# Cumulative sums of log decays stored by head in DRAM, and a head's rows loaded in 4 KB pieces

**Trace summary.** One profiled execution on the slowest core, in us unless ns is written; L12 is line 12 of the kernel. 1 busy time (PEld: TensorE's weight loads), 2 busy tenths in 40 slices (PEclk: granted clock), 3 DMA queues, 4 the chain that ended last, 5 costly groups with the idle time before them and its releaser, 6 DMA issues. The chain is left out here.

```text
span 733.8 us, 11419 instructions; the slowest of 8 cores (702.1 to 733.8 us)
## 1 busy us (share of the span) xinstructions
PE 627.6 (86%) x4434; PEld 385.5 (53%) x4434; DVE 416.7 (57%) x870; ACT 274.8 (37%) x458; POOL 182.7 (25%) x301
## 2 busy tenths in 40 slices
PE   0796989999999886489899998989898999879865
PEld 0464226954678433235446566575665746556522
DVE  3367369997343205428557588584975848543222
ACT  4255223382434105233424444345443444413220
POOL 0102000270100003251452715336163360311000
PEclk9879569899999997789899999979998999979989
DMA  8998024738300432571642615154160330405550
GB/s 262 308 301 276 18 77 102 225 117 289 114 2 1 164 97 64 58 223 19 120 160 61 226 20 127 36 63 114 23 131 25 63 87 3 142 33 172 173 199 30
DMA packets 36854, 86.72 MB, mean 118 GB/s; under 512 B 11608, under 2 KB 21312, under 8 KB 30528
## 3 DMA queue, kind: packets, MB, share of 16 engines
q1 hardware_dynamic: 36800, 85.99, 41.6%
HBM read 84.88 MB, written 1.09 MB: 117 GB/s over the span
## 5 line engine op out<-in xcount | busy, mean ns | idle before, releaser
L113 PE MATMUL ps<-g_h_hi,g_w_hi 128*128 128x512 f16 (+2 forms) x368 | 135.9, 375 | 27.7 <-ACT g_late L1276 13.5
L114 PE MATMUL ps<-g_h_lo,g_w_hi 128*128 128x512 f16 (+2 forms) x368 | 135.7, 375 | 0.0
L115 PE MATMUL ps<-g_h_hi,g_w_lo 128*128 128x512 f16 (+2 forms) x368 | 135.2, 373 | 0.0
L113 PEld LDWEIGHTS ps<-g_h_hi,g_w_hi 128*128 128x128 f16 (+1 forms) x368 | 38.1, 103 | 66.4 <-issue 34.2
L115 PEld LDWEIGHTS ps<-g_h_hi,g_w_lo 128*128 128x128 bf16 (+1 forms) x368 | 38.3, 104 | 40.7 <-issue 9.1
L1052 DVE TENSOR_TENSOR g_w_lo<-g_w,g_w_hi 128x1024 bf16<-128x1024 f32 x15 | 23.5, 1570 | 61.2 <-ACT g_w_hi L1232 61.2
L1216 ACT ACTIVATE c_n_sb<-ps,c_s_neg 128x128 f32<-128x128 f32 x56 | 20.5, 367 | 100.7 <-PE ps L1595 89.5
L1119 POOL TENSOR_TENSOR c_base<-g_late,c_base 128x120 f32<-128x120 f32 (+14 forms) x120 | 42.8, 357 | 54.3 <-DMA g_late<-diagonal_blocks 43.8
L114 PEld LDWEIGHTS ps<-g_h_lo,g_w_hi 128*128 128x128 f16 (+1 forms) x368 | 37.9, 103 | 31.8 <-issue 6.6
L1129 POOL TENSOR_TENSOR g_late<-g_late,g_csum 128x1024 f32<-128x1024 f32 x8 | 17.6, 2200 | 129.1 <-DMA g_late<-cumulative_sums 129.1
L1121 POOL TENSOR_TENSOR c_base<-c_base 128x120 f32<-128x120 f32 (+14 forms) x120 | 40.5, 338 | 9.4
(11 more groups left out here) (300 smaller groups left out, 1333.2 us busy)
## 6 DMA issues: line engine op xcount, KB each, us to landing
g_ring<-in_w_own SPq DMA_DIRECT2D x38, 1024.0 KB, 6.4
g_w<-in_w_kv SPq DMA_DIRECT2D x24, 512.0 KB, 12.2
a_ada<-in_w_mod SPq DMA_DIRECT2D x8, 1024.0 KB, 6.5
g_late<-diagonal_blocks SPq DMA_DIRECT2D x32, 256.0 KB
a_xt<-in_xt_dram SPq DMA_DIRECT2D x8, 512.0 KB, 10.4
g_late<-cumulative_sums SPq DMA_DIRECT2D x8, 512.0 KB, 12.0
g_w<-in_w_latent SPq DMA_DIRECT2D x1, 1024.0 KB, 12.0
b_uk<-in_uk_dram SPq DMA_DIRECT2D x1, 1024.0 KB, 7.6
```

The lines of the kernel that those rows point to most:

```text
L113: pe.matmul(out, a_hi, b_hi, start=first, stop=False)
L114: pe.matmul(out, a_hi, b_lo, start=False, stop=False)
L115: return pe.matmul(out, a_lo, b_hi, start=False, stop=last)
```

**Old kernel.**

- time before: 738.92 us, median of 2 runs (737.17 to 740.66)
- the profiled execution: 735.54 us; span of its slowest core 733.8 us
- spans of the 8 cores: 702.1 to 733.8 us
- busy share of the span: TensorE 86%, VectorE 57%, ScalarE 37%, GpSimd 25%
- granted TensorE clock, slowest core: 0.912 over the span; 0.85 from 257 to 330 us
- delta phase, from 257 us: TensorE busy 51.27 of 73 us (257 to 330), then 41 to 43 of each 45 us
- DMA, whole span: 36,854 packets, 86.72 MB, mean 118 GB/s

**Computes.**

```python
def gated_delta_rule(q, k, v, g, beta):
    ...
    decay = jnp.cumsum(g, axis=-1)
    ...
    gamma = jnp.exp(jnp.where(causal, decay[..., :, None] - decay[..., None, :], -jnp.inf))
    kb = k * beta[..., None]
    a_mat = jnp.where(strict, jnp.einsum('bhnid,bhnjd->bhnij', kb, k) * gamma, 0.0)
    ...
    sol = lax.linalg.triangular_solve(a_mat + eye, rhs, left_side=True, lower=True)
    ...
    attn = jnp.einsum('bhnid,bhnjd->bhnij', q, k) * gamma
```

**Change tried.** The scratch is laid out as [H, T] in place of [NT*H, P]. The store becomes eight stores, one for each tile of 128 tokens, of 8 rows (heads) of 512 bytes. A head's sums then lie in one run of 4 KB, and `row_load` reads that run once for each partition, in place of eight runs of 512 bytes. The bytes written and the waits between the engines are the same, but for the count of the stores.

```diff
--- before.py
+++ after.py
@@ -553,10 +553,11 @@
             for m in range(2):
                 sp.dma_start(g.w32[:, m], g.w_kv[m]).then_inc(g.w_in[m], 16)
             sp.wait_ge(job_out, JOB["sums"] + 1)
-            sp.dma_start(g.csum_dram, sum_rows).then_inc(sums_out, 16)
+            for i in range(NT):
+                sp.dma_start(g.csum_dram[:, i * P:(i + 1) * P], sum_rows[i * H:(i + 1) * H]).then_inc(sums_out, 16)
             for s in range(DSA_HALF, LAST_HALF):
                 stream(sp, g, s)
-            sp.wait_ge(sums_out, 16)
+            sp.wait_ge(sums_out, 16 * NT)
 
         @block.gpsimd
         def _(pool):
@@ -925,7 +926,7 @@
                 if 0 <= n - 3 < H:
                     gate(n - 3)
 
-            dve.wait_ge(sums_out, 16)
+            dve.wait_ge(sums_out, 16 * NT)
             for m in range(2):
                 dve.wait_ge(g.w_cast, m + 1)
                 nc.vector.tensor_tensor(g.w_lo[:, m], g.w32[:, m], g.w_hi[:, m], ALU.subtract).then_inc(g.w_ready, 1)
@@ -1081,7 +1082,7 @@
 
                 if h:
                     sp.wait_ge(gam_ok, h)
-                sp.dma_start(span, bass.AP(g.csum_dram.tensor, h * P, [[0, P], [H * P, NT], [1, P]])).then_inc(row_in, 16)
+                sp.dma_start(g.ga, g.csum_dram[h].partition_broadcast(P)).then_inc(row_in, 16)
 
             row_load(0)
             sp.dma_start(gn[:], g.gdn_norm_g[0].partition_broadcast(P)).then_inc(gn_in, 16)
@@ -1799,7 +1800,7 @@
     scratch = lambda n, s, d=F32: nc.dram_tensor(n, s, d, kind="Internal").ap()
     g.diag_dram = scratch("diagonal_blocks", [NT, 16, NT, 16])
     g.rows_dram = scratch("bias_rows", [H, K_BUCKETS])
-    g.csum_dram = scratch("cumulative_sums", [NT * H, P])
+    g.csum_dram = scratch("cumulative_sums", [H, T])
 
     with nc.cleanup_on_exit(), ExitStack() as ctx:
         g.ps = ctx.enter_context(nc.psum_tensor("ps", [P, 8 * BANK], F32))
```

**Estimate beforehand.** TensorE was taken to set the pace, starved twice while the delta stage fills. From 739 us, 15 us of waits less a fifth to a third for the clock left 11 to 12 off: about 727 us, range 718 to 738.

**Effect.** Change in run time: -4.1%.

| | before | after |
|---|---|---|
| median time, all runs | 740.68 us | 707.08 us |
| after / before | | 0.9587, 95% interval 0.9525 to 0.9649 |
| profiled execution, span of its slowest core | 735.54, 733.8 us | 700.01, 698.2 us |
| spans of the 8 cores | 702.1 to 733.8 us | 684.0 to 698.2 us |
| granted TensorE clock, slowest core | 0.912 | 0.932 |

The kernel became 4.1% faster (3.5 to 4.8%), some 31 us, where 11 to 12 us had been forecast. Some executions of any of these kernels show a low granted clock on some cores from the first microseconds on; the ratio above and the times given for the experiments leave them out, unless it is said that they are of all runs, and beside them stand stretches of the trace that begin at the first row load.

A forecast was written before the change was run, and what follows sets the result against it.

The forecast's parts named there:

- Where the change acts: Delta stage's row loads: TensorE idles 6.72 and 10.02 us, via ScalarE casts awaiting w_kv pieces issued behind row loads.
- Why the load was slow: Row load's packets: the change removes three quarters or more, 128 pieces of 4 KB in place of 1024 of 512 bytes.
- How fast the new load is: New row load: 6 to 9 us in company, from 4.2 us for a like broadcast; w_kv pieces 8 to 11 us sooner.
- TensorE's waits in the first heads: First wait of 6.7 us covered, and about 8 of the second's 10.0; about 15 us off TensorE's path.
- The later heads: Later heads of the delta stage: TensorE is fed there, so an earlier row gives nothing.
- The clock: Lower granted clock for a denser TensorE, taking back a fifth to a third of the 15 us gain.
- The sum: Whole kernel: 739 less 11 to 12, about 727 us.
- The way to a slower time: 128 readers of one 4 KB row crowd memory; row takes 20 us or more, kernel about 754 us; over 2% slower 0.03.

**Why the prediction was right in its direction and wrong in its size and in two of its causes.**

**The measured outcome and its cause.** The kernel became 4.1% faster, because a head's row load (its 1024 cumulative sums to all 128 partitions, 512 KB) landed in 4.6 us in place of 12.0 (medians of eight; 17.4 in the first two heads before), and all that was issued behind it in the one SyncE queue came sooner. TensorE had less to wait for, and ran at a higher granted clock. The load had been slow because the eight 512-byte places that each of 128 partitions reads lay 4096 bytes apart in DRAM. With 512-byte pieces 576 bytes apart it landed in 5.2 us and the kernel took 708.35 us; with 512-byte pieces 4608 bytes apart it landed in 4.9 us and the kernel took 704.0; in a kernel with both kinds of load the ones 4096 bytes apart took 11.9 us beside 4.6. The fast layouts were also stored in eight parts and the slow one in one; no run separates that. The mechanism in the memory or the DMA engines is not shown either: only that from 262 to 274 us, with the first slow load under way, the engines were busy 13 to 20% of the time and moved 40 to 43 GB/s.

By the Trainium skill, "DMA: Bandwidth & Descriptors", section "Latency and other measured facts", copies slow down where rows in HBM lie at large powers of two, and a few KiB of padding mend it, which it puts down to channels that collide, as an inference. Its figures are 207 GB/s at a pitch of 512 KiB, 164 at 2 MiB and 103 at 4 MiB, with 214 as the full rate, and 192 bytes of padding did not help. These runs agree in kind at 4096 bytes, 12 against 5 us; but the slowdown comes at a far smaller pitch here, and 512 bytes of padding were enough. The same page's section "Specifications" has 512 bytes as enough for a transfer at line rate; these runs show that pieces of 512 bytes cost little, 4.9 and 5.2 us against 4.6 with pieces of 4 KB.

**Where the change acts: right.** The prediction read two waits of TensorE, 6.72 and 10.02 us, back through ScalarE's casts to w_kv pieces queued behind the row loads. After, both are gone. With the w_kv piece issued ahead of the row load, and the load as slow as before, the kernel took 722.96 us against 738.47 and 749.23 of the kernel before on that chip, and the same two waits were gone.

**Why the load was slow: wrong.** The prediction had the number of packets as the cause, 1024 of 512 bytes against 128 of 4 KB. It is the distance between the pieces: with as many pieces of the same size at another distance the load was fast. That the new layout made the load faster, as forecast, was luck in this step: it changes both.

**How fast the new load is: mis-sized in part.** The prediction took 4.2 us from a like broadcast of one 4 KB row, and raised it to 6 to 9 us for its company. In the first head, with other transfers under way, it was 5.8 us on the slowest core, at the lower end; in the second 4.0, and in the median of all eight 4.6.

**TensorE's waits in the first heads: somewhat small.** The prediction put 15 us on the two waits, the first in full and 8 of the 10.0 us. Both went in full, 16.7 us, and on the slowest cores TensorE's idle time in the first three heads fell by 19.0 us.

**The later heads: wrong.** They were said to gain nothing, as TensorE is fed there. They gave 5.1 us in the median of the cores, and 7.1 on the slowest: with the new load in the first three heads alone, they took 308.0 and 311.4 us in two runs; with it in the later heads alone, 303.0. Most of it is shorter busy time and not waiting: in the median of the cores TensorE's idle time there fell by 2.1 us and its busy time by 4.6. Which wait or clock it hangs on stays open.

**A path that the prediction did not see.** The 8 KB stores of the diagonal blocks are issued behind a row load too, and the queue waits for them. Where the w_kv piece had been put ahead of a slow row load, 17.8 us went by from the first store's issue to the next load of the queue (285.62 to 303.44), against 6.4 us in the kernel after (282.07 to 288.49), and TensorE stood 17.0 us at one product. In the kernel before it was 13.7 us (295.95 to 309.63), but that product waited only 2.3 us there and 2.0 after, so the path adds almost nothing to the measured gain. It is one reason why the faster load gave more than the other order of the issues did.

**The clock: wrong in sign, the largest error.** The prediction took back a fifth to a third of the gain for a lower granted clock under a denser TensorE; of 15 us that is 3 to 5, and its sum used 3 to 4. The clock of the first three heads rose, from 0.85, 0.86 and 0.90 to 1.00, 0.96 and 0.96, and TensorE's busy time there fell from 106.5 to 98.6 us, 7.9 us for the same instructions. In the rows of before the clock falls in the idle stretches: TensorE stood from 301.1 to 311.14 us, and from 305 to 313 us the clock was 0.50, that is 1.2 GHz.

```profile
305.00:313.00 8.00, 1.85 (x5) 0.72 (x6) 3.88 (x2) 4.88 (x8) 5.48 (x3) 0.50 0.39 108
```

With the two waits filled by 70 products that compute nothing of use, and no load changed, the first two heads ran at 1.00 and took 75.3 us in place of 82.1 on the slowest core. By the Trainium skill, "TensorE: Matmul & The Clock Gate", section "What's actually happening", the slow state is the default and activity releases it; these rows agree.

**The sum.** On the slowest cores, 15 less 3 to 4 had been forecast. Measured from the first row load to the merge it was 443.1 less 409.2, 33.9 us: 19.0 of idle time and 7.9 of busy time, by the clock, in the first three heads, and 7.1 in the rest (1.6 idle, 5.5 busy). The first row load went out 1.5 us sooner besides, which nothing in the change explains; over the cores it went out at 245 to 259 us before and 246 to 256 after. The median core gained 22.9 us over the same stretch; the slowest gained more because the cores had been apart in the first three heads (115.0 to 131.8 us) and are not now (103.5 to 106.0). The forecast had been read from one core, the slowest.

**The way to a slower time: didn't come.** The prediction had named, at a chance of 0.03, 128 readers of one contiguous 4 KB row that crowd the memory, at 20 us or more for a load. The load took 4.6 us; it was the old layout that was slow.

**What to carry to other kernels.**

When a small load takes long while the DMA engines are mostly idle, look at the distance between the places that it reads before its piece size: the same 512-byte pieces went from 12 to 5 us when their distance went from 4096 to 4608 bytes. Price a slow transfer by everything behind it in its queue, also the stores that the queue itself waits for: such a path can cost nothing until another is removed, and then 17.0 us in one wait. A wait of TensorE that is removed gives its length and the clock that it had cost, here 19.0 and 7.9 us; don't charge a denser TensorE for a lower clock unless rows show it.

**What the runs showed of the hardware that was not expected.**

- A 512 KB load in 1024 pieces of 512 bytes landed in 11.9 us with its sources 4096 bytes apart, 4.9 us at 4608 bytes and 5.2 us at 576 bytes. With 128 pieces of 4 KB it was 4.6 us.
- For 12 of the 18 us of the first slow load the DMA share was 0.13 to 0.20 at 40 to 43 GB/s, with other loads queued behind it; from 262 to 270 us, with the load's sources 576 bytes apart, it was 0.77.
- The granted clock of the first head's stretch rose from 0.85 (32.4 us) to 1.00 (31.0 us) when its wait of 6.7 us was filled with 28 products.
